# Modulation off TensorE's norm waits, a last tile inside the column sums, and two heads' values in one PSUM bank

## The chip, the cores and the metric

The kernel runs as one program on one core of a Trainium2 chip. The metric is the device time of one execution in microseconds (us); lower is better. A core has TensorE (PE, the matrix engine, with weight loads shown as PEld), VectorE (DVE), ScalarE (ACT), GpSimd (POOL), and SyncE (SP), which here issues the DMA transfers. Each engine works through its own queue in order, and engines wait for one another on semaphores.

## The reference, cut to what matters

Two blocks follow each other over 256 latent tokens of 1024 features. The first has two layers; in its first layer 256 context tokens run beside the latent ones (512 columns), and each layer is: feed-forward, mixer, feed-forward, each ended by a layer norm of the residual sum. Shift, scale and gate of each sublayer are columns of a modulation that is computed from two condition vectors.

```python
def adaln_modulation(cond, w_ada, b_ada):
    return jnp.split(jax.nn.silu(cond) @ w_ada + b_ada, N_MOD, axis=-1)      # 9 parts of 1024

def ffn_sublayer(x, shift, scale, gate, w_gu, w_down, g, b):
    y = swiglu(modulate(x, shift, scale), w_gu, w_down)                       # modulate: x * (1 + scale) + shift
    return deepnorm_residual(x, MACARON_WEIGHT * gate * y, g, b)              # layer_norm(ALPHA * x + y, g, b)

def first_block(x, c, ctx, c_ctx, ...):
    for layer in range(DEPTH):                                                # DEPTH = 2
        mods_lat = [m[:, None, :] for m in adaln_modulation(c, ada_w[layer], ada_b[layer])]
        mods_ctx = adaln_modulation(c_ctx, ada_w[layer], ada_b[layer])
        x = ffn_sublayer(x, *mods_lat[0:3], ...)                              # ctx likewise
        # layer 0: DeltaNet scan beside a convolution module; layer 1: grouped attention
        x = deepnorm_residual(x, mods_lat[5] * o_lat, ln_g[layer, 1], ln_b[layer, 1])
        x = ffn_sublayer(x, *mods_lat[6:9], ...)

def masked_softmax(s, mask): ...
def hybrid_layer(x, mem, ...):                                                # second block, two layers
    proj = rmsnorm(x, norm_g) @ w_in
    ya = moba_attention(qa, ka, va).reshape(b, s, 512) * jax.nn.silu(a_g)     # 8 heads of 64
    yb = dsa_attention(qb, kb, vb, qi, ki, wi).reshape(b, s, 512) * jax.nn.silu(b_g)   # 8 heads of 64
    ym = memory_attention(q, km, vm) * jax.nn.silu(m_g)                       # 4 heads of 128
    ...
```

At 256 tokens both masked branches come down to `p = masked_softmax(q k^T * scale, mask)` and `o = p v` over two blocks of 128 queries and up to 256 keys.

## The kernel before, in words

Tensors lie with features on the 128 partitions and tokens along the free dimension, in tiles of 128 features by 512 (later 256) tokens. A weight matrix is streamed from HBM through a ring of three slots by SP. ScalarE rounds each 128x512 half of a slot to a high part (L2238), VectorE takes the low part (L2484; in the second block every other one is GpSimd's, L2958), and each product of a weight tile with an activation tile is three matmuls: high by high (L1907), low by high (L1908), high by low (L1910). Activations are split in the same way by `dual`: ScalarE the high part (L2242), GpSimd (L2963) or VectorE (L2489) the low one.

`order()` writes out one order of all steps, by hand. Every engine's program walks through this list and issues the steps that are its own, so the list fixes the order within each queue. Work that is to lie beside other work is a generator: `pump` advances the first of `gens` by one step, and `linear` calls it after every fourth k-step by the pace in `pos["auto"]` (so many steps over so many pump points).

The modulation has 18 groups of 512 columns for each layer. After the first four, most are computed on VectorE by `ada_vec`: for each of eight chunks of a group's transposed weights one `tensor_tensor_reduce` for each condition (L2508, which the trace shows as a custom instruction and a read of its accumulator), with SP loading four chunks ahead. Lists are handed to each `ffn` as `early` (beside gate/up) and `late` (beside the down projection). Five groups go another way: (layer 0, 15), (0, 16), (1, 7), (1, 16) and (1, 17). For these `fill_load` has SP load eight 128x512 chunks unsplit at the start of a down or output projection; `fill` lets TensorE multiply them in fp32 (L1949) at fixed points of the norm that follows; ScalarE copies the row (`fill_row`), and `fill_turn` (L1955) and `ada_mod` turn it to columns afterwards.

A norm works as follows. `residual` (L2562) leaves tile k of the sum in `Xt[k]`; `Sums.add` has ScalarE square it (L2262) and adds tile and square to two accumulators, on GpSimd for the first seven tiles (L2967) and on VectorE for the last (L2519). `finish` has TensorE multiply each accumulator with a column of ones (`colsum`, L1972), a few small VectorE and ScalarE steps make mean and reciprocal root (L2526 to L2537, L2270), and `spread` (L1978) sends each back to all partitions. Then come `ln_sub` (L2580), `ln_mul` (L2586), `ln_mod` (L2591 and, for the context tokens, ScalarE's L2288) and `dual`, tile by tile. The `Norm` of five of these (after three feed-forwards and both mixers) feeds the next linear directly: `side_by_side` starts it with the first tile and lets the others follow. In these five, `norm.after` makes each tile's `dual` wait for the last filler. Where no filler is left, `fill` advances `fillers`, other linear work that a few norms have ready.

In the second block `attend` works through the heads by steps: at one step a pair's `scores`, later one head's `probs_turn` (TensorE transposes, ScalarE copies the result, L2431), and one head's `values` at the step after its turn. A head of 64 features uses 64 partitions of a bank:

```python
v = it["v"]
pe.matmul(o[:, 0:128], v[0], pt[:, 0:128], start=True, stop=True)
pe.matmul(o[:, 128:256], v[0], pt[:, 128:256], start=True, stop=False)
ins = pe.matmul(o[:, 128:256], v[1], pt[:, 256:384], start=False, stop=True)
```

(L2175 to L2177); `sink` then gates the head (L2919, 64x256) and splits it (L2242, L2489).

Of the kernel before, what the change touches and what calls it, by code (L numbers as in the profile page):

```python
# [10 lines left out]
ACTF = mybir.ActivationFunctionType  # L11
# [4 lines left out]
KD = D // 128  # L16
# [217 lines left out]
def build(nc, nch, W, PRM, CST, XT, MT, OUT, stage="all"):  # L234
    ctx = ExitStack()
    with ctx:
# [99 lines left out]
        def order():  # L336
# [10 lines left out]
            gens, later, trickle, filler, filled, fillers, lower = [], [], [], [], [], [], []  # L347
# [152 lines left out]
            class Sums:  # L500
                def __init__(self, n, both=True, need=()):
                    self.n, self.both, self.count = n, both, 0
                    self.s, self.q, self.p = list(need), list(need), list(need)

# [5 lines left out]
                def add(self, ap, need, last=False):  # L510
# [4 lines left out]
                    eng = "dve" if last else "pool"  # L515
# [124 lines left out]
            def fill_load(l, g, free):  # L640


                bank, bfree, bi = banks.get()
                for k in range(KD):
                    if not signals.at:
                        side.append([("ada_w", (l,), 128 * k, 128, 512 * g, 512, 0)])
                    yield "fill_load", l, g, k, pos["a"], free
                    pos["a"] += 1
                for k in range(KD):
                    filler.append(("fill", l, g, k, bank, bfree))  # L650
                filled[:] = [l, g, bank, bi]

# [13 lines left out]
            def fill_end():  # L666

                if not filled:
                    return
                l, g, bank, bi = filled  # L670
                filled.clear()
                row, rfree, ri = tmps.get()
                yield "fill_row", l, g, row, bank, rfree
                banks.give(bi, ("ada_row", l, g))

                def turned():
                    b, free, bi2 = banks.get()
                    yield "fill_turn", l, g, row, b, free
                    tmps.give(ri, ("ada_t", l, g))
                    yield "ada_mod", l, g, 2, b  # L680
                    banks.give(bi2, ("mod", l, g))

                later.append(turned)
# [35 lines left out]
            class Norm:  # L719
# [14 lines left out]
                def tile(self, k):  # L734
# [10 lines left out]
                    t = yield from dual(m[:, 0:n], XM[k][0][:, 0:n], XM[k][1][:, 0:n], self.read[k] + self.after)  # L745
# [17 lines left out]
            def next_norm(n, keep, sums, g, b, nxt):  # L763
                norm = Norm(n, keep, g, b, nxt)
                norm.after = [("fill", *filled[0:2], KD - 1)] if filled else []
                yield from norm.chain(sums)
                assert not filler
                later.append(fill_end)
# [20 lines left out]
            def ffn(f, n, xs, ms, ln, nxt, early=(), late=(), free=(), gap=None):  # L789
# [3 lines left out]
                if early:  # L793
                    slots = Rot([B(2 * KD * T + (KF + m) * T, T) for m in range(KF - 4, KF)])
                    for i in range(4):
                        slots.give(i, *free)
                    crow = [[B(2 * KD * T + (KF - 4 + 2 * s + h) * T, T) for h in range(2)] for s in range(2)]
# [2298 lines left out]
```

## Time and profile before

| | us |
|---|---|
| median of 3 runs | 2686.22 |
| lowest, highest | 2682.33, 2690.29 |
| profiled execution, its own time | 2689.78 |
| its span | 2688.0 |

The profile is one execution, taken by the hardware profiler. The span runs from the first to the last recorded instruction; the profiled execution's own time lies a little above it. "Granted clock" is the share of TensorE's full clock that the chip let it have; its mean over the span is 0.976. An fp32 matmul shows as two records in the trace, one on rounded (fp32r) or split operands as one. In a timeline row the first number is the start, the second the time from start to end of the instructions that were joined to one row, and the bracket the idle time of that engine before the row with what ended it.

### The profile page before, as it was taken

The page shows a single profiled execution, that of the slowest core. Times are in us where ns is not written, and L with a number is a line of the kernel's source. Part 1 is how long each engine was busy: PE and PEld are TensorE (multiplying, and loading weights), DVE is VectorE, ACT ScalarE, POOL GpSimd, SP SyncE. Part 2 cuts the span into 40 slices and gives each one's busy share as a digit, 9 for nine tenths or more (in the row PEclk, how much of TensorE's full clock was granted, in tenths as well). Part 3 has the DMA queues.
Part 4 walks back from the last instruction along what each step waited for, and adds up shares of the span by engine and source line. Part 5 has one row for each costly group of instructions (what it writes and reads, how often), then busy time and mean ns, then how long its engine had stood idle before and what let it go on. Part 6 is the DMA issues. An engine that isn't in the chain of part 4 may idle for free.

```text
span 2688.0 us, 42913 instructions
## 1 busy us (share of the span) xinstructions
PE 2550.3 (95%) x16408; PEld 2195.1 (82%) x16408; DVE 1721.6 (64%) x3368; ACT 1228.8 (46%) x2326; POOL 666.7 (25%) x604
## 2 busy tenths in 40 slices
PE   8999999997879999999999998999989999999998
PEld 5777787886767888887888887789989889888888
DVE  4786476898866676355654455665654577746666
ACT  4223324751253533324333225655545577555684
POOL 1101122003213111112111113021125533655335
PEclk9999999998979999999999999999989999999999
DMA  6554441220003454433443532336544444544434
GB/s 270 170 189 150 157 170 66 79 87 2 3 1 103 154 184 156 162 136 110 159 162 102 200 122 80 125 110 188 181 142 134 148 137 134 167 139 146 142 126 142
DMA packets 119035, 358.52 MB, mean 133 GB/s; under 512 B 13104, under 2 KB 15280, under 8 KB 118448
## 3 DMA queue, kind: packets, MB, share of 16 engines
q1 hardware_dynamic: 118832, 355.78, 39.7%
q8 instruction: 131, 2.15, 0.3%
q14 instruction: 72, 0.59, 0.1%
HBM read 354.68 MB, written 1.05 MB: 132 GB/s over the span
## 4 chain that ended last, share of the span: by engine, by line
PE 74%; DVE 9%; ACT 6%; issue 3%; DMA 3%; POOL 2%; SPq 1%; DVEq 0%; ACTq 0%; POOLq 0%
PE ps L1907 20%; PE ps L1910 20%; PE ps L1908 20%; DMA ring<-w_stream 3%; ACT spl L2238 2%; PE ps L1949 1%; DVE spl L2484 1%; DVE big L2700 1%; PE ps L1972 1%; PE ps L2150 1%; PE ps L1919 1%; DVE work L2508 1%; DVE big L2508 1%; PE ps L1921 1%; PE ps L1920 1%
## 5 line engine op out<-in xcount | busy, mean ns | idle before, releaser
L1907 PE MATMUL ps<-bigr,spl 128*128 128x256 f32 (+1 forms) x3880 | 1322.3, 341 | 46.6 <-DVE spl L2484 24.4
L1910 PE MATMUL ps<-bigr,spl 128*128 128x256 f32 (+1 forms) x3880 | 1303.2, 336 | 5.4 <-POOL bigr L2963 5.0
L1908 PE MATMUL ps<-bigr,spl 128*128 128x256 f32 (+1 forms) x3880 | 1300.5, 335 | 0.0
L2484 DVE TENSOR_TENSOR spl<-ring,spl 128x512 fp32r<-128x512 f32 x840 | 665.0, 799 | 625.6 <-ACT spl L2238 621.7
L2238 ACT ACTIVATE spl<-ring 128x512 fp32r<-128x512 f32 x1024 | 632.1, 627 | 775.5 <-PE ps L1910 558.9
L1907 PEld LDWEIGHTS ps<-bigr,spl 128*128 128x128 f32 x3880 | 740.0, 191 | 148.0 <-issue 30.9
L1910 PEld LDWEIGHTS ps<-bigr,spl 128*128 128x128 f32 x3880 | 739.5, 191 | 86.7 <-POOL bigr L2963 11.9
L1908 PEld LDWEIGHTS ps<-bigr,spl 128*128 128x128 f32 x3880 | 740.7, 191 | 74.6 <-issue 1.7
L2963 POOL TENSOR_TENSOR bigr<-work,bigr 128x512 fp32r<-128x512 f32 (+1 forms) x200 | 210.0, 1055 | 940.1 <-ACT bigr L2242 940.1
L2958 POOL TENSOR_TENSOR spl<-ring,spl 128x512 fp32r<-128x512 f32 x184 | 249.9, 1359 | 286.6 <-ACT spl L2238 286.2
L2242 ACT ACTIVATE bigr<-work 128x512 fp32r<-128x512 f32 (+2 forms) x240 | 123.3, 517 | 269.3 <-DVE work L2568 164.4
L2967 POOL TENSOR_TENSOR work<-work,X 128x512 f32<-128x512 f32 (+1 forms) x36 | 41.0, 1139 | 218.5 <-DVE X L2562 218.5
L2700 DVE SCALAR_TENSOR_TENSOR big<-big,prm 128x512 f32<-128x512 f32 x120 | 94.7, 830 | 0.0
L2568 DVE TENSOR_TENSOR work<-work,ps 128x512 f32<-128x512 f32 (+1 forms) x88 | 54.5, 620 | 47.1 <-PE ps L1910 32.9
L2508 DVE CUSTOM_DVE_ANT_0 big<-big,prm 128x512 f32<-128x512 f32 x108 | 82.5, 764 | 0.0
L2508 DVE CUSTOM_DVE_ANT_0 big<-big,small 128x512 f32<-128x512 f32 x108 | 82.5, 764 | 0.0
L2262 ACT ACTIVATE work<-X 128x256 f32<-128x256 f32 (+1 forms) x80 | 39.3, 497 | 86.3 <-DVE X L2562 74.4
L2967 POOL TENSOR_TENSOR work<-work 128x512 f32<-128x512 f32 (+1 forms) x50 | 64.5, 1289 | 54.7 <-ACT work L2262 54.7
L2508 DVE CUSTOM_DVE_ANT_0 work<-big,small 128x512 f32<-128x512 f32 x84 | 69.6, 829 | 0.0
L2508 DVE CUSTOM_DVE_ANT_0 work<-big,prm 128x512 f32<-128x512 f32 x84 | 64.5, 768 | 0.0
L1972 PEld LDWEIGHTS ps<-cst,work 128*128 128x128 f32 x240 | 35.3, 216 | 24.7 <-POOL work L2967 7.0
L1919 PE MATMUL ps<-spl,bigr 128*128 128x512 f32 (+1 forms) x128 | 52.4, 409 | 1.8 <-DVE spl L2484 1.0
(307 smaller groups left out, 2423.5 us busy)
## 6 DMA issues: line engine op xcount, KB each, us to landing
ring<-w_stream SPq DMA_DIRECT2D x512, 512.0 KB, 3.5
big<-w_stream SPq DMA_DIRECT2D x278, 256.0 KB, 3.3
big<-w_stream SPq DMA_DIRECT2D x16, 512.0 KB, 11.4
X<-x_t SPq DMA_DIRECT2D x2, 1024.0 KB, 13.9
cst<-consts SPq DMA_DIRECT2D x1, 1537.5 KB, 9.5
X<-mem_t SPq DMA_DIRECT2D x1, 1024.0 KB, 5.7
out_t<-X SPq DMA_DIRECT2D x8, 128.0 KB, 2.1
prm<-params SPq DMA_DIRECT2D x1, 252.5 KB, 2.7
```

What stands on the lines that cost most here:

```text
L1907: pe.matmul(out, hi, x[0], start=k == 0, stop=False)
L1908: pe.matmul(out, lo, x[0], start=False, stop=False)
L1910: finish(pe.matmul(out, hi, x[1], start=False, stop=k == nk - 1), tile, key if k == nk - 1 else None)
L1919: pe.matmul(outs[i], src[0][:, a:b], hi, start=k == 0, stop=False)
L2238: act.activation(hi_half(h), raw_half(h), ACTF.Copy).then_inc(*sig("hi", h))
L2242: act.activation(hi, raw, ACTF.Copy).then_inc(*sig("dhi", u))
L2484: dve.tensor_tensor(lo_half(h), raw_half(h), hi_half(h), SUB).then_inc(*sig("lo", h, by="lo_dve"))
L2508: ins = dve.tensor_tensor_reduce(slot if s == conds - 1 else wk[7 + j % 2], slot, crow[s][h], 1.0, start, MUL, ADD, col)
L2700: ins = dve.scalar_tensor_tensor(two(CF[m]), YP[m][:, :, j:j + 256], a, two(CF[m]), MUL, ADD)
L2958: pool.tensor_tensor(lo_half(h), raw_half(h), hi_half(h), SUB).then_inc(*sig("lo", h, by="lo_pool"))
L2963: pool.tensor_tensor(lo, raw, hi, SUB).then_inc(*sig("dlo", u, by="dlo_pool"))
L2967: ins = pool.tensor_copy(dst, src) if copy else pool.tensor_tensor(dst, dst, src, ADD)
```

## The change

1. The filler path is gone: `fill_load`, TensorE's `fill` step, `fill_row`, `fill_turn`, `fill_end`, `norm.after`, and the argument `gap`. Its five groups join the lists of `ada_vec`. The first feed-forward's late list gets (0, 15), the second's early list (0, 16), the third's early list (1, 7), and the fourth, which had none, an early list of (1, 16) and (1, 17), for one condition each, in slots of its own. `fill(n)` now only advances `fillers`, and `finish` calls it at other places.
2. `Sums.add` no longer adds the last tile and its square to the accumulators. `finish` hands them to `colsum` as further operands, and `colsum` loops over operands outside and 128-column pieces inside. This holds for every norm that uses `Sums`.
3. `values_two` computes two heads of a masked branch at one step, in turn, into the two halves of one bank's partitions; one `gate_out` and one `dual` of 128 rows follow. Heads with 128 features keep `values`.

```diff
     def add(self, ap, need, last=False):
 ...
-        eng = "dve" if last else "pool"
+        eng = "pool"
+        if last:
+            self.last, self.last_sq, self.sq_at = [(ap, need)], [(sq, [("sq", u)])], i
+            return
 ...
     def finish(self, count, eps, fills=(0, 0, 0)):
         if not self.both:
             yield from fill(fills[0])
-            c = yield from columns(n, [(accQ, self.q), (accS, self.p)])
+            c = yield from columns(n, [(accQ, self.q), (accS, self.p)] + self.last_sq)
+            sqs.give(self.sq_at, ("colsum", c[0]))
 ...
-        yield from fill(2)
-        yield "colsum", us, bs, [(accS, self.s)], n, sfree
-        yield from fill(1)
-        c = yield from columns(n, [(accQ, self.q)])
+        yield "colsum", us, bs, [(accS, self.s)] + self.last, n, sfree
+        c = yield from columns(n, [(accQ, self.q)] + self.last_sq)
+        sqs.give(self.sq_at, ("colsum", c[0]))
 ...
         mean = yield from spread(n, col[:, 0:nb], [("ln_mean", u)])
+        yield from fill(2)
+        yield "inverse", u, col[:, 8:8 + nb], col[:, 4:4 + nb]
         yield from fill(1)
-        yield "inverse", u, col[:, 8:8 + nb], col[:, 4:4 + nb]
         r = yield from root_spread(n, c)
         yield from fill(4)

-            t = yield from dual(m[:, 0:n], XM[k][0][:, 0:n], XM[k][1][:, 0:n], self.read[k] + self.after)
+            t = yield from dual(m[:, 0:n], XM[k][0][:, 0:n], XM[k][1][:, 0:n], self.read[k])

     def fill(n):
         for _ in range(n):
-            if filler:
-                yield filler.pop(0)
-            elif fillers:
+            if fillers:
                 yield from advance(fillers[0])

-    xs, ms = yield from ffn(0, T, ..., todo[0:8], todo[8:11], [("ada", 0, 3)], (0, 15))
+    xs, ms = yield from ffn(0, T, ..., todo[0:8], todo[8:12], [("ada", 0, 3)])
-    xs, ms = yield from ffn(1, T, ..., todo[13:19], todo[19:21], [("so", 7)], (1, 7))
-    xs, ms = yield from ffn(2, T, ..., todo[22:27], todo[27:30], [("down", 1, KD - 1)], (1, 16))
+    xs, ms = yield from ffn(1, T, ..., todo[12:19], todo[19:21], [("so", 7)])
+    xs, ms = yield from ffn(2, T, ..., todo[21:27], todo[27:30], [("down", 1, KD - 1)])
-    xs, tsum = yield from ffn(3, L, xs, ms, ("ln_g12", "ln_b12"), None)
+    xs, tsum = yield from ffn(3, L, xs, ms, ("ln_g12", "ln_b12"), None, todo[30:32], (), [("attn_out", KD - 1)])

     def colsum(u, b, squares, n, free):
-        for t in range(n // 128):
-            for i, (ap, need) in enumerate(squares):
-                w.all(need, done)
-                ins = pe.matmul(b[:, t:t + 1], ap[:, 128 * t:128 * t + 128], P("ones")[:, 0:1], start=i == 0, stop=i == len(squares) - 1)
+        for i, (ap, need) in enumerate(squares):
+            w.all(need, done)
+            for t in range(n // 128):
+                ins = pe.matmul(b[:, t:t + 1], ap[:, 128 * t:128 * t + 128], P("ones")[:, 0:1], start=i + t == 0, stop=i == len(squares) - 1, skip_group_check=True)

     # attend
-        if c:
+        if len(c) > 1 and c[0][0]["mask"]:
+            yield from values_two(c.pop(0), c.pop(0))
+        elif c and not c[0][0]["mask"]:
             yield from values(*c.pop(0))

+    def values_two(u, pair, b, free):
+        w.all(free, done)
+        for it, turned, _ in pair:
+            w.wait_ge(*done("ptc", turned))
+            w.all(it["vneed"], done)
+        for k, at, q0 in ((0, 0, 0), (0, 128, 128), (1, 256, 128)):
+            for it, _, pt in pair:
+                ins = pe.matmul(b[it["rows"], q0:q0 + 128], it["v"][k], pt[:, at:at + 128], start=k == 0, stop=at != 128)
+        ins.then_inc(*sig("av", u))

     def sink(o, t, m=m):
-        yield "gate_out", u, w[rows_, 0:L], o, G[m][rows_, :], [t, tG[m]] + free
+        yield "gate_out", u, w[:, 0:L], o, G[m], [t, tG[m]] + free
 ...
-            x = yield from dual(w[rows_, 0:L], Y[m][0][rows_, :], Y[m][1][rows_, :], [("gate_out", u)] + fl + f_mn, "dve")
+            x = yield from dual(w[:, 0:L], *Y[m], [("gate_out", u)] + fl + f_mn, "dve")
```

## Rows read from the trace of the kernel before

**Rows 1.** The page, part 1: busy time, share of the span, instructions of each engine.

```profile
PE 2550.3 (95%) x16408; PEld 2195.1 (82%) x16408; DVE 1721.6 (64%) x3368; ACT 1228.8 (46%) x2326; POOL 666.7 (25%) x604
```

**Rows 2.** The page, part 4: the chain that ended last, by engine.

```profile
PE 74%; DVE 9%; ACT 6%; issue 3%; DMA 3%; POOL 2%; SPq 1%; DVEq 0%; ACTq 0%; POOLq 0%
```

**Rows 3.** Timeline of TensorE in the norm after the first feed-forward.

```profile
...
426.90 0.95 PE L1972 MATMUL ps<-cst,work 128*128 128x1 f32 x8
...
428.68 1.02 PE L1949 MATMUL ps<-big,c 128*128 128x512 f32 x2
429.54 1.05 PE L1978 MATMUL ps<-cst,small 128*128 128x128 f32 x8
430.43 3.60 PE L1949 MATMUL ps<-big,c 128*128 128x512 f32 x8
434.88 0.47 PE L1907 MATMUL ps<-bigr,spl 128*128 128x512 f32 x1 [0.85 <-issue]
...
```

**Rows 4.** Timeline of VectorE in the same stretch.

```profile
423.32 0.88 DVE L2562 SCALAR_TENSOR_TENSOR X<-ps,small,X 128x256 f32<-128x256 f32 x2 [1.03 <-PE ps L1910]
...
428.88 1.28 DVE L2580 TENSOR_TENSOR X<-X,ps 128x512 f32<-128x512 f32 x2
430.63 0.69 DVE L2586 TENSOR_TENSOR X<-X,ps 128x512 f32<-128x512 f32 x1 [0.47 <-PE ps L1978]
...
```

**Rows 5.** Timeline of ScalarE there, and in the odd layer's norm.

```profile
...
434.15 0.63 ACT L2242 ACTIVATE bigr<-work 128x512 fp32r<-128x512 f32 x1 [2.20 <-PE ps L1949]
...
1790.78 0.72 ACT L2242 ACTIVATE bigr<-work 128x256 fp32r<-128x256 f32 x2 [4.58 <-PE ps L1949]
...
```

**Rows 6.** Windows: busy time of PE, PEld, DVE, ACT, POOL, granted clock, DMA.

```profile
...
423.00:435.00 12.00, 11.09 (x51) 6.57 (x50) 8.77 (x22) 2.38 (x5) 3.21 (x7) 1.00 0.01 1
...
866.00:1080.00 214.00, 213.39 (x944) 176.34 (x943) 150.91 (x307) 85.27 (x144) 34.55 (x27) 1.00 0.48 158
...
1635.50:1639.00 3.50, 3.14 (x29) 3.06 (x28) 0.36 (x2) 1.27 (x5) 0.00 (x0) 0.99 0.91 356
1639.00:1642.20 3.20, 3.20 (x18) 3.20 (x17) 1.05 (x2) 1.56 (x4) 1.13 (x2) 0.50 0.01 3
...
2009.80:2014.50 4.70, 4.69 (x20) 4.41 (x21) 1.39 (x4) 2.07 (x5) 3.66 (x5) 0.51 0.16 42
...
```

**Rows 7.** Timeline of TensorE: the second of two column sums in the odd layer.

```profile
...
1636.91 1.05 PE L1972 MATMUL ps<-cst,work 128*128 128x1 f32 x8 [0.36 <-ACT small L2266]
...
```

**Rows 8.** Timeline of TensorE: behind a filler load's burst; a filler row turned.

```profile
...
1119.20 0.47 PE L1907 MATMUL ps<-bigr,spl 128*128 128x512 f32 x1 [0.92 <-DVE spl L2484]
...
1633.08 1.05 PE L1955 MATMUL ps<-cst,work 2*128 2x2 f32 x8
...
```

**Rows 9.** Timeline of TensorE: values of one head.

```profile
...
2217.34 0.43 PE L2175 MATMUL ps<-big 128*64 128x128 f32 x2
2217.61 0.38 PE L2176 MATMUL ps<-big 128*64 128x128 f32 x2
2217.82 0.38 PE L2177 MATMUL ps<-big 128*64 128x128 f32 x2
...
```

**Rows 10.** Groups by line, TensorE: busy us, mean ns, idle before and releasers.

```profile
...
L2175 PE MATMUL ps<-big 128*64 128x128 f32 x64 | 13.6, 293 | 6.0 <-ACT big L2431 6.0
...
```

**Rows 11.** Timeline of TensorE: decay gates, alternating the halves of a bank.

```profile
...
660.57 1.95 PE L2027 MATMUL ps<-work,cst 128*64 128x256 f32 x16
...
```

**Rows 12.** Groups by line, VectorE, 866 to 1080 (second feed-forward, gate/up).

```profile
L2484 DVE TENSOR_TENSOR spl<-ring,spl 128x512 fp32r<-128x512 f32 x78 | 65.3, 843 | 53.4 <-ACT spl L2238 52.9
L2508 DVE CUSTOM_DVE_ANT_0 big<-big,small 128x512 f32<-128x512 f32 x24 | 17.9, 744 | 0.0
...
L2508 DVE DVE_READ_ACCUMULATOR2_ANT small<- 128x1 f32 x96 | 7.5, 79 | 0.0
...
```

**Rows 13.** Groups by line, TensorE, 95 to 280 (first feed-forward, gate/up).

```profile
L1907 PE MATMUL ps<-bigr,spl 128*128 128x512 f32 x245 | 97.7, 399 | 13.9 <-DVE spl L2484 13.9
...
```

**Rows 14.** Timeline of TensorE: column sums after the fourth feed-forward.

```profile
...
2002.50 0.58 PE L1972 MATMUL ps<-cst,work 128*128 128x1 f32 x2 [6.77 <-POOL work L2967]
...
```

More of the change, by code:

```diff
@@ L346, in order @@
             arows = Rot([arow[:, 0:512], arow[:, 512:1024]])
-            gens, later, trickle, filler, filled, fillers, lower = [], [], [], [], [], [], []
+            gens, later, trickle, fillers, lower = [], [], [], [], []
             def new():
@@ L503, in __init__ @@
                     self.s, self.q, self.p = list(need), list(need), list(need)
+                    self.last, self.last_sq = [], []
                 def acc(self, eng, dst, src, copy, need):
@@ L638, in ada_vec @@
                         yield CUT
[L640 to L651, printed above, removed]
             def rest():
@@ L787, in layer_norm, with ffn @@
                 return [[x] for x in xs], following
-            def ffn(f, n, xs, ms, ln, nxt, early=(), late=(), free=(), gap=None):
+            def ffn(f, n, xs, ms, ln, nxt, early=(), late=(), free=()):
                 l, j = f // 2, f % 2
@@ L793, in ffn @@
                 if early:
-                    slots = Rot([B(2 * KD * T + (KF + m) * T, T) for m in range(KF - 4, KF)])
+                    at_, rows = (2 * KD * T + (2 * KF - 4) * T, 2 * KD * T + (KF - 4) * T) if n == T else (19456, 27904)
+                    slots = Rot([B(at_ + m * T, T) for m in range(4)])
                     for i in range(4):
                         slots.give(i, *free)
-                    crow = [[B(2 * KD * T + (KF - 4 + 2 * s + h) * T, T) for h in range(2)] for s in range(2)]
+                    crow = [[B(rows + (2 * s + h) * T, T) for h in range(2)] for s in range(2)]
                     gens.append(ada_vec(2 * f, early, slots, crow, free, None))
@@ L838, in ffn @@
                     yield "sqrt_table",
-                if gap:
-                    yield from fill_load(*gap, [("up", f, KF - 1)])
                 gate = yield from gate_cols(l, 2 + 6 * j, 0.5)
@@ L880, in conformer_norm @@
                 us = new()
-                yield "colsum", us, bs, [(accS, sums.s)], T, sfree
-                u, b, bi, col, cfree, ci = yield from columns(T, [(accQ, sums.q)])
+                yield "colsum", us, bs, [(accS, sums.s)] + sums.last, T, sfree
+                u, b, bi, col, cfree, ci = yield from columns(T, [(accQ, sums.q)] + sums.last_sq)
+                sqs.give(sums.sq_at, ("colsum", u))
                 pos["cf_sums"] = ("colsum", u)
@@ L1287, in values, with values_two @@
                     banks.give(bi, t)
+                def values_two(first, second):
+                    pair = [(it, u, pt) for it, (u, pt, _) in (first, second)]
+                    b, free, bi = banks.get()
+                    u = new()
+                    yield "values_two", u, pair, b, free
+                    for _, (_, _, pti) in (first, second):
+                        PT.give(pti, ("av", u))
+                    t = yield from first[0]["sink"](b[:, 0:L], ("av", u))
+                    banks.give(bi, t)
                 a, c, slots, lag = [], [], [], 1
@@ L1877, in store @@
                 sp.dma_start(OUT[:, k, 0:L], Xt[k][:, 0:L]).then_inc(*sig("stored", k, n=16))
-            run({f.__name__: f for f in (start, load, ada_load, cond_load, fill_load, load_memory, store)})
+            run({f.__name__: f for f in (start, load, ada_load, cond_load, load_memory, store)})
             w.wait_ge(*done("stored", KD - 1))
@@ L1942, in ada_raw @@
                 finish(ins, tile, ("ada", l, g) if k == KD - 1 else None)
-            def fill(l, g, k, bank, free):
-                if k == 0:
-                    w.all(free, done)
-                    w.wait_ge(*done("fill_in", l, g, KD - 1))
-                a = 96 + 4 * k
-                pe.matmul(bank, c4[:, a:a + 128], B((KD + k) * T, T), start=k == 0, stop=k == KD - 1).then_inc(*sig("fill", l, g, k))
-            def fill_turn(l, g, row, bank, free):
-                w.wait_ge(*done("ada_row", l, g))
-                w.all(free, done)
-                for q in range(4):
-                    ins = pe.matmul(bank[:, 2 * q:2 * q + 2], row[0:2, q * 128:(q + 1) * 128], P("ident")[0:2, 0:2], start=True, stop=True)
-                ins.then_inc(*sig("ada_t", l, g))
             def ada_turn(l, gs, row, bank, free):
@@ L2253, in ada_row @@
                 act.activation(row[rows, :], bank[rows, :], ACTF.Copy).then_inc(*sig("ada_row", l, g))
-            def fill_row(l, g, row, bank, free):
-                w.wait_ge(*done("fill", l, g, KD - 1))
-                w.all(free, done)
-                act.activation(row[0:2, :], bank[0:2, :], ACTF.Copy).then_inc(*sig("ada_row", l, g))
             def square(u, sq, ap, need):
```

52 lines of the change are left out of this document (11 added, 41 removed).

## The prediction

> **What bounds the kernel now.** I read the page first. TensorE is busy for 95% of the span and VectorE for 64% [rows 1], and in the chain of waits that ended last TensorE holds 74% [rows 2]. So time is gained only where TensorE stands still, computes something that can go, or runs at the lower of its two clocks. The timelines show three such places, which the change touches: the waits in the norms, in which TensorE multiplies filler rows and column sums while ScalarE and VectorE work out a mean and a root [rows 3 to 5]; stretches at granted clock 0.50 (1.2 GHz) [rows 6]; and small fp32 products in the second block [rows 9 to 11].
>
> In the norm after the first feed-forward the residual of the last tile starts at 423.32 and ends near 424.20 [rows 4]; the next linear starts on TensorE at 434.88 [rows 3]. The last filler group, eight records and 3.60 us, starts at 430.43, and ScalarE's first split of the new tiles waits 2.20 us for its end, to 434.15 [rows 3, 5]. Three other norms have this shape; the fifth, in the odd layer, waits 4.58 us [rows 5].
>
> **The change, part by part** (minus is a gain).
>
> *Fillers out of the norms.* First the chain at full clock. VectorE's two additions go. The four matmuls (eight records, 0.95 us) over the last tile can follow its residual at once, those over the accumulated squares and the last square come after, so at some 0.85 from one to the next the second sum ends at 424.20 + 3 x 0.85 = 426.8 instead of 426.90 + 0.95 = 427.85. The root's spread loses the filler pair that stood before it (428.68 to 429.54), but VectorE reaches its first multiply only after two subtractions (1.28 us): mean spread, reciprocal, subtractions, 429.35 in place of 430.63 [rows 3, 4]. The 2.20 us wait of the split is gone. Together the linear starts near 431.4: -3.5 us in each of four norms. In the odd layer the pair and the longer wait give -3.9.
>
> I don't expect the clock to stay up for that. Today it is 1.00 all through this wait, 423 to 435 [rows 6], with filler matmuls between the sums [rows 3]. After the change it holds column sums, spreads and idle time only. The trace has such a stretch in small: from 1635.5 on two column sums, the second of them after 0.36 us of idle [rows 7], and dense work again behind them. The clock is 0.99 up to 1639 and then 0.50 up to 1642.2, although TensorE has no gap there [rows 6]. After the longer stop that ends at 2009.8 it stays at 0.51 for 4.7 us of dense work [rows 6]. So in each norm I take a fall while the last sums run, near 426.3. The rest of the sums and both spreads, 0.95 and 1.05 us a piece, then take twice as long, which eats some 2.2 of the 3.5 (-1.3 left), and the next linear runs about 5.2 us at half speed, of which half is lost: +2.6. Net +1.3 in four norms, **+5.2**; in the odd layer, whose wait is shorter, -3.9 + 1.0 + 1.4 = **-1.5**. Bounds: -3.5 and -3.9 with the clock up (-17.9 in all); +4 each (+20) if the half-speed stretch doubles.
>
> The Trainium skill ("TensorE: Matmul & The Clock Gate", Why this matters for your kernels) tells the reader to avoid TensorE's long idle gaps between bursts of matmuls, since these lower the clock. By that rule it would stay up here, as no idle gap would exceed some 2 us; [rows 6, 7] show a fall after 0.36 us of idle, so I give it only the chance of rival 1.
>
> *What else the fillers cost.* Turning a filler row to columns takes eight records and 1.05 us on TensorE [rows 8], five times; one stands ahead of an idle stretch. -4 x 1.05 = **-4.2** (bounds -5.3, 0). Each filler group came as a burst of eight 256 KB loads in the down projection; behind one, linears wait 0.92 us for a split [rows 8]. Five such gaps stand behind the bursts, 0.9 us each, 4.4 in all; I take **-3.5** (bounds -4.4, 0), since other loads remain.
>
> *The same columns on VectorE.* Three groups for two conditions and two for one make 64 more products with row sum. In the second feed-forward's gate/up one takes 744 ns and its read 79, a tile split 843 [rows 12]. Between two pump points lie four k-steps, 12 matmuls at 0.226 us (213.39 / 944, [rows 6]), 2.71 us. VectorE owes in that time 2 x 0.822 for a step, 0.843 for a split and 0.17 for its share of the gating: 2.66 when a step comes at every point. With 51 steps over 60 points today it owes 2.41, after the change, with 59, 2.63: under 2.71, barely. In the first feed-forward, with 67 over 60, it owes 2.85, an excess of 60 x 0.14 = 8.4, and there TensorE waits 13.9 us for splits [rows 13], while in the second it idles for 0.6 us in all (214.00 - 213.39, [rows 6]). I take **+2** for the second, +0.5 for the first's down projection (27 to 35 steps over 36 points, no norm beside them), 0.2 for the third (43 to 51) and 0.7 for the fourth (19, one condition each): **+3.4**, bounds 0 and +14, as in the first. This work was in no queue that ends a norm, and SP's loads for it are asked for at pump points, when their buffers have long been read, so no weight load waits behind them.
>
> *The last tile as operand.* Where the sums stand in norms other than the five, four to eight records are added and one or two VectorE additions leave. In the conformer's, the memory's and the final norm a little goes each way, and no row prices it: eight more records of 0.12 (0.95 / 8, [rows 3]) in each, against a VectorE wait of the same size: 0, bounds -4 and +4. After the fourth feed-forward the wait of 6.77 us for the last tile of the following sums [rows 14] gets four more records (0.24 each at the lower clock), and three filler linears whose tile splits stand ahead of VectorE's first subtraction now follow the mean: **+2.5** (bounds 0, +5).
>
> *Two heads in one bank.* A head's three products start 0.22 us apart [rows 9], 0.66 in all; 32 heads make 21.1 us. The pair writes partitions 0 to 63 and 64 to 127 in turn. The kernel has a row for that: the decay gates alternate the halves of a bank, 16 records of 256 columns in 1.95 us [rows 11], 0.12 each, while a head's two records of 128 columns take 0.22, so 256 columns alone would take 0.22 a record: half the time. I take the full overlap for 16 pairs, 16 x 0.66 = **-10.6** (bounds 0, -13.6, which is all of [rows 10]'s first line's busy time). And values waited 6.0 us in nine places for ScalarE's copy of the turned probabilities [rows 10]; the first head of a pair was the one that found it late, and now both run when the second is copied, one slot later: **-4** (bounds 0, -6.0). One gating and one split of 128 rows in place of two of 64 relieve VectorE, which is not the bound there: 0.
>
> The Trainium skill speaks against this part: the same page ("TensorE: Matmul & The Clock Gate", Part 3, Packing small matmuls) says that a weight load overlaps a running matmul only where the row group differs, and here both heads use all rows. By that the pair would gain nothing, -10.6 would be 0, and the sum 10.6 higher; the 1.95 us in [rows 11], all with the same rows, speak against it. It is in rival 2.
>
> **Sum:** 5.2 - 1.5 - 4.2 - 3.5 + 3.4 + 0 + 2.5 - 10.6 - 4 = -12.7. The profiled execution took 2689.78 (span 2688.0 and 1.8 around it), so it would be 2677.1; the median of the runs shown is 3.6 lower, 2686.22, and I carry the difference to it: **2673.5 us**.
>
> **Rivals.**
> 1. The clock stays up in the five waits: -17.9 in place of +3.7, 21.6 less, **2652**. For it: no long idle gap. Against it: [rows 6, 7].
> 2. The pairs don't overlap, and the wait for the turned copy only moves to the second head: 14.6 less gain, partly made up by fewer instructions, some 2: **2686**. For it: each head's copy still comes at ScalarE's pace. Against it: [rows 11].
> 3. VectorE becomes the bound of the second feed-forward as it is of the first: +14 in place of +2, **2685.5**. For it: 2.63 of 2.71. Against it: the average stays under.
> 4. Slower: half clock in all five norm waits for long. If the fall comes before the sums, all of them and the spreads take twice as long (4.5 us in place of 2.2, so the chain loses 1.0), and if dense work then runs 10 us at 1.2 GHz, half of that is lost: +6.0 each, five make +30 in place of +3.7, and 2673.5 + 26.3 = **2700**. It makes the kernel slower from a net 3.3 us a wait on ((12.7 + 3.7) / 5). For it: a fall in every one. Against it: dense work regained the clock in 3.2 and 4.7 us [rows 6].
>
> **How the numbers follow.** Forecast 0.54 (own range 2664 to 2684), rival 1 0.15, rival 2 0.13, rival 3 0.08, rival 4 0.10. A measurement can tell 0.3% from no change, 8.1 us: faster means under 2678.2. Of the forecast's own range some 0.7 lies there (0.38), with rival 1 0.53, and a little of 2 and 3 where other terms do better: 0.56. Slower than 2694.3 needs rival 4 or the upper bounds of several unknown terms: 0.10. Range 2653 to 2692: a tenth below (rival 1 with luck) and a tenth above.
>
> **What would show it.** Right: granted clock 0.50 inside 423 to 440 and its like; the next linear about 10 us after the last; no filler or turning rows; six value matmuls in some 0.7 us with no wait for ScalarE's copy; TensorE's waits for splits in the second feed-forward under 4 us. Wrong: clock 1.00 through the norms (2652), the pairs at 1.3 us (2686), or waits for splits of over 10 us.

## The result, and the profile after

The changed kernel took 2650.05 us (median of 4 runs, 2646.86 to 2655.46) against 2685.01 (4 runs): ratio 0.9869, 95% interval 0.9852 to 0.9886, some 35 us faster. Two later series gave 0.9894 (0.9876 to 0.9911) and 0.9890 (0.9877 to 0.9904), 28 to 30 us. The forecast was 2673.5, 12.7 us under before, with a range down to 2653: the direction was right, the size was less than half of it, by the later series too.

First the page after: busy time, granted clock in 40 slices, and the chain of waits.

```profile
PE 2511.1 (95%) x16400; PEld 2181.7 (82%) x16400; DVE 1736.7 (66%) x3441; ACT 1217.2 (46%) x2307; POOL 666.2 (25%) x604
...
PEclk9999998999899999999999998999999999999999
...
PE 70%; DVE 11%; ACT 6%; DMA 5%; issue 4%; POOL 2%; SPq 0%; DVEq 0%; ACTq 0%; POOLq 0%
```

TensorE lost 39 us of busy time, VectorE gained 15 [rows 1]; TensorE's share of the chain fell from 74% to 70% and VectorE's rose from 9% to 11% [rows 2].

Next TensorE in the norm after the first feed-forward, which answers to [rows 3] (the line numbers have moved: L1931 is the column sum, L1937 the spread, L1880 the next linear).

```profile
419.68 0.95 PE L1931 MATMUL ps<-cst,work 128*128 128x1 f32 x8
420.81 1.05 PE L1931 MATMUL ps<-cst,X 128*128 128x1 f32 x8 [0.18 <-DVE X L2520]
421.72 2.74 PE L1931 MATMUL ps<-cst,work 128*128 128x1 f32 x16
424.32 3.76 PE L1937 MATMUL ps<-cst,small 128*128 128x128 f32 x16
430.21 0.79 PE L1880 MATMUL ps<-bigr,spl 128*128 128x512 f32 x1 [2.13 <-ACT bigr L2205]
430.81 0.63 PE L1881 MATMUL ps<-bigr,spl 128*128 128x512 f32 x1
```

And the windows of that stretch, which answer to [rows 6] (busy time of PE, PEld, DVE, ACT, POOL, granted clock, DMA share, GB/s).

```profile
419.80:422.50 2.70, 2.52 (x24) 2.43 (x23) 1.81 (x8) 0.63 (x1) 0.00 (x0) 1.00 0.00 0
422.50:430.20 7.70, 5.58 (x27) 5.29 (x26) 3.84 (x9) 1.53 (x3) 3.06 (x6) 0.51 0.00 1
430.20:435.90 5.70, 5.55 (x12) 3.97 (x13) 5.59 (x9) 2.98 (x5) 3.85 (x3) 0.50 0.10 17
436.50:440.00 3.50, 3.50 (x18) 2.88 (x17) 2.95 (x5) 2.51 (x5) 1.29 (x1) 1.00 0.17 69
```

The reader is to see three things. The fillers are gone. The clock is 1.00 while the first sums run, 0.51 during the rest of the wait, and still 0.50 for the first 5.7 us of dense work. And yet the linear starts 10.5 us after the sums begin, where before it started 11.8 us after the first filler (423.12 to 434.88).

Last a pair of heads in the timeline, which answers to [rows 9], and then the group of its line L2140, which answers to [rows 10].

```profile
2182.84 0.88 PE L2140 MATMUL ps<-big 128*64 128x128 f32 x12
2183.65 0.55 PE L2120 MATMUL ps<-cst,big 128*128 128x128 f32 x3
```

```profile
L2140 PE MATMUL ps<-big 128*64 128x128 f32 x192 | 14.0, 280 | 1.6 <-ACT big L2389 1.5
```

One pair takes 0.81 us from its first start to what follows. Before, a single head took 0.80 from its first start (2217.34, [rows 9]) to the next instruction, whose row in the trace of before is:

```profile
2218.14 0.55 PE L2161 MATMUL ps<-cst,big 128*128 128x128 f32 x3
```

To see where the time went I cut each trace at the same matmuls of the linears (the first product of a weight tile, counted from the start; each trace has 4008), and compared the stretches. "Measured" is the mean of three traces of the changed kernel against the mean of two with the code of before in that stretch: the trace of before and that of the kernel with the pairs alone (below); for the pairs, of before alone.

| term | forecast, us | measured, us |
|---|---|---|
| pairs of heads (overlap, waits) | -14.6 | -19.2 |
| five norm waits, with the linear behind | +3.7 | -2.6 |
| load bursts (three down projections) | -3.5 | -5.8 |
| turning rows, and VectorE's products in the other stages behind the norms | -0.8 | +0.4 |
| other norms and sums, the scan among them | +2.5 | -3.2 |
| first gate/up (nothing changed there) | 0 | -1.3 |
| sum | -12.7 | -31.7 |

The row on other norms and sums is mostly the scan (-3.6), and that is not shown to be of the change. The scan's length goes with the time that the clock is at 0.50 inside it: 61 us in the trace of before (a scan of 212.2 us), 51 in the other with the same code (207.7), 44 in the changed kernel's three (206.1 to 206.5). But two kernels that add the last tile on VectorE as before (the groups alone, and the one without the last tile, both below) had 44 us too (205.7 and 205.9), and two traces of the best version, one kernel, had 51 and 41 (208.7 and 206.0).

### The profile page after: what moved, and what is told of

Read it like the earlier page. It is cut to its first block, busy times and chain, and to the rows that moved or that the text cites. A ratio compares the mean times of both kernels' runs of the same rounds, so it can differ in the third digit from the quotient of the medians.

```text
span 2645.4 us, 42880 instructions
## 1 busy us (share of the span) xinstructions
PE 2511.1 (95%) x16400; PEld 2181.7 (82%) x16400; DVE 1736.7 (66%) x3441; ACT 1217.2 (46%) x2307; POOL 666.2 (25%) x604
## 3 DMA queue, kind: packets, MB, share of 16 engines
HBM read 355.20 MB, written 1.05 MB: 135 GB/s over the span
## 4 chain that ended last, share of the span: by engine, by line
PE 70%; DVE 11%; ACT 6%; DMA 5%; issue 4%; POOL 2%; SPq 0%; DVEq 0%; ACTq 0%; POOLq 0%
PE ps L1880 19%; PE ps L1883 19%; PE ps L1881 19%; DMA ring<-w_stream 5%; ACT spl L2201 2%; DVE work L2466 2%; DVE big L2466 2%; PE ps L1931 1%; DVE spl L2442 1%; DVE big L2658 1%; PE ps L2109 1%; PE ps L1892 1%; PE ps L1937 1%; PE ps L1894 1%; PE ps L1893 1%
## 5 line engine op out<-in xcount | busy, mean ns | idle before, releaser
L1880 PE MATMUL ps<-bigr,spl 128*128 128x256 f32 (+1 forms) x3880 | 1326.0, 342 | 50.9 <-DVE spl L2442 22.5
L1880 PEld LDWEIGHTS ps<-bigr,spl 128*128 128x128 f32 x3880 | 741.8, 191 | 151.4 <-DVE spl L2442 29.0
L1883 PEld LDWEIGHTS ps<-bigr,spl 128*128 128x128 f32 x3880 | 741.4, 191 | 85.8 <-POOL bigr L2921 10.2
L2205 ACT ACTIVATE bigr<-work 128x512 fp32r<-128x512 f32 (+1 forms) x224 | 116.8, 524 | 256.9 <-DVE work L2526 166.0
L2466 DVE CUSTOM_DVE_ANT_0 big<-big,small 128x512 f32<-128x512 f32 x128 | 97.4, 761 | 0.0
L2466 DVE CUSTOM_DVE_ANT_0 big<-big,prm 128x512 f32<-128x512 f32 x128 | 97.4, 761 | 0.0
L2466 DVE CUSTOM_DVE_ANT_0 work<-big,small 128x512 f32<-128x512 f32 x96 | 78.6, 818 | 0.0
L2466 DVE CUSTOM_DVE_ANT_0 work<-big,prm 128x512 f32<-128x512 f32 x96 | 74.4, 775 | 0.0
L1931 PEld LDWEIGHTS ps<-cst,work 128*128 128x128 f32 x304 | 41.4, 207 | 16.1 <-POOL work L2925 7.7
L1931 PE MATMUL ps<-cst,work 128*128 128x1 f32 x304 | 40.6, 255 | 14.0 <-POOL work L2925 7.5
```

Of the source, the lines that this page charges most:

```text
L1880: pe.matmul(out, hi, x[0], start=k == 0, stop=False)
L1883: finish(pe.matmul(out, hi, x[1], start=False, stop=k == nk - 1), tile, key if k == nk - 1 else None)
L1931: ins = pe.matmul(b[:, t:t + 1], ap[:, 128 * t:128 * t + 128], P("ones")[:, 0:1], start=i + t == 0, stop=i == len(squares) - 1, skip_group ...
L2205: act.activation(hi, raw, ACTF.Copy).then_inc(*sig("dhi", u))
L2466: ins = dve.tensor_tensor_reduce(slot if s == conds - 1 else wk[7 + j % 2], slot, crow[s][h], 1.0, start, MUL, ADD, col)
```

## The experiments

Times are medians; ratios are against runs of the kernel before on the same chip.

**The changed kernel again** (two series).

> The changed kernel once more, for a second trace and a closer ratio. Theory: the trace of the changed kernel was shorter than that of before by 42.6 us, of which 35 stand in the medians; the part that repeats is the pairs (19.5 us in the second block), 4.7 for the turning rows, 5.2 for the load bursts, and some 1.2 us in the scan for VectorE's two additions; ratio 0.987, some 2650 us. Rival: the 6.3 us that the scan and the 3.7 that the memory's sums in the odd layer gained are of the change too, and come again in this trace.

> The changed kernel a third time, as the base of this call: ratio 0.988, some 2652 us.

2656.44 and 2654.84 us; ratios 0.9894 and 0.9890, a little less gain than was expected. The pairs came again within 0.1 us in every trace; the norms scattered by up to 2.9 us each (-1.9 to +1.0 in the one after the second feed-forward). The -1.9 is in the second trace; TensorE there at the begin of the sums and at the linear's start, and the windows:

```profile
1223.16 0.95 PE L1931 MATMUL ps<-cst,work 128*128 128x1 f32 x8
1232.01 0.79 PE L1880 MATMUL ps<-bigr,spl 128*128 128x512 f32 x1 [2.13 <-ACT bigr L2205]
```

```profile
1223.20:1228.60 5.40, 5.14 (x44) 4.86 (x43) 2.76 (x12) 0.93 (x2) 0.00 (x0) 1.00 0.00 0
1228.70:1232.00 3.30, 1.18 (x6) 0.88 (x5) 2.80 (x6) 1.23 (x2) 0.00 (x0) 0.50 0.02 5
1232.00:1235.50 3.50, 3.36 (x7) 2.27 (x8) 3.43 (x5) 2.35 (x4) 2.56 (x2) 0.50 0.00 0
```

Here the clock falls 5.5 us after the sums begin, and the linear starts 8.9 us after them; in the first norm above it was 2.9 and 10.5.

In the scan the three traces are 1.2 to 1.6 us shorter than that of the pairs alone, but the two kernels with the last tile on VectorE are shorter too (2.0 and 1.8), and the kernel with the last tile alone is 0.6 longer: neither the theory's 1.2 us for VectorE's two additions nor the rival's scan is shown. The memory's sums gained some 2 us in one trace and nothing in the other two against it, so the rival fell there too.

**The pairs alone, and all but the pairs.**

```diff
-        if c:
-            yield from values(*c.pop(0))
+        if len(c) > 1 and c[0][0]["mask"]:
+            yield from values_two(c.pop(0), c.pop(0))
 ...
```

> The kernel before with two heads' values in one bank and nothing else of the change. Theory: a pair replaces two groups that took 0.80 us each from the first start to what follows by one of 0.81, and the waits for ScalarE's copy go: -19.5 us, some 2665.5. As the prediction sized it: -14.6, 2670. Rival (no overlap of the halves, only waits and the row of small instructions): -4 to -8, 2677 to 2681.

> The changed kernel with each masked head's values, gating and split by itself as before. Theory: the pairs' 19.5 us come back, some 2669.5. If the parts help one another less: 2664.

Alone 2663.18, ratio 0.9931 (0.9915 to 0.9948): -18.5 us by the ratio, so the rival fell. All but the pairs: 2673.35, 0.9962 (0.9949 to 0.9975): -10.2, that is 18 less than with them. Within these intervals the pairs are worth what the stages show, and independent of the rest.

**The pair's products head by head.**

```diff
-        for k, at, q0 in ((0, 0, 0), (0, 128, 128), (1, 256, 128)):
-            for it, _, pt in pair:
+        for it, _, pt in pair:
+            for k, at, q0 in ((0, 0, 0), (0, 128, 128), (1, 256, 128)):
```

> The changed kernel with the pair's six products issued head by head (three into the lower half of the partitions, then three into the upper), all else the same: one step, one bank, one gating. Theory: the alternation of the halves is what overlaps; without it a pair takes some 1.4 us in place of 0.81, 16 x 0.6 = +9.6 us, some 2660. Rival: the gain of the pairs is the waits and the entry into each group, not the overlap: within 2 us of the changed kernel, 2650.

2659.32, ratio 0.9904 (0.9888 to 0.9920), by its time not to be told from the changed kernel (0.9894 on the same chip). The trace tells more. Its timeline and its group of the pair's line:

```profile
2187.94 1.14 PE L2140 MATMUL ps<-big 128*64 128x128 f32 x12
2189.01 0.55 PE L2120 MATMUL ps<-cst,big 128*128 128x128 f32 x3
```

```profile
L2140 PE MATMUL ps<-big 128*64 128x128 f32 x192 | 18.3, 281 | 1.3 <-ACT big L2389 1.3
```

Head by head a pair takes 1.07 us, alternating 0.81; two heads apart took 2 x 0.80 = 1.60. So alternation gives 0.26 a pair, 16 x 0.26 = 4.2 us (3.2 in the stages), and 0.53 a pair, 8.5 us, comes as soon as the two heads stand next to each other. That part is overlap as well, as the single records of these three groups show. In all three a head's six records start within 0.60 us of each other, at the same spacing; what differs is when the second head starts: 0.007 us after the first where they alternate, 0.275 where it is issued behind the first, which then still has half its records to start. 0.80 + 0.007 and 0.80 + 0.275 are the two times. The expected loss of 9.6 was too large, as it took head by head for no overlap, and the rival's 2 too small.

**The last tile as an operand, alone.** The kernel before with `colsum`, `Sums.add` and `finish` of the change, the fillers left in.

> The kernel before with the last tile and its square as operands of the column sums and nothing else; the fillers stay, and the tiles' splits go on waiting for the last of them. Theory: in these five waits TensorE itself is the bound from the last linear to the last filler, so 16 more records of 0.11 us add 1.8 us in each of four norms and 0.9 in the odd one; 1.5 go in the scan, where VectorE's two additions stood on the chain, and 0.8 at the end: +5, some 2689. Rival: the shorter chain to the mean is what counts, with or without fillers: -1 a norm and the same elsewhere, -7, 2677.

2697.72, ratio 1.0038 (1.0025 to 1.0050): 10 us slower, twice the theory's 5 and against the rival. TensorE in the norm after the first feed-forward (L1956 are fillers, L1979 sums, L1985 spreads), and the windows there:

```profile
424.11 1.88 PE L1956 MATMUL ps<-big,c 128*128 128x512 f32 x4
425.83 0.95 PE L1979 MATMUL ps<-cst,work 128*128 128x1 f32 x8
426.64 1.03 PE L1979 MATMUL ps<-cst,X 128*128 128x1 f32 x8
427.53 1.10 PE L1956 MATMUL ps<-big,c 128*128 128x512 f32 x2
428.47 2.90 PE L1979 MATMUL ps<-cst,work 128*128 128x1 f32 x16
431.23 2.05 PE L1985 MATMUL ps<-cst,small 128*128 128x128 f32 x8
```

```profile
424.00:431.00 7.00, 7.00 (x39) 5.52 (x38) 1.81 (x8) 0.63 (x1) 0.00 (x0) 0.86 0.00 0
431.00:436.00 5.00, 5.00 (x19) 3.97 (x20) 2.15 (x5) 0.30 (x1) 3.09 (x6) 0.51 0.02 7
```

TensorE stands still nowhere from 424 to 436, so 16 more records lengthen the wait; and the clock falls inside it, although TensorE is busy for all of those 12 us. Where it fell a norm's stage grew by 4.8 us (after the first two feed-forwards), where it stayed by 1.5 (the two others with 512 columns).

**The groups on VectorE alone.** The changed kernel with the sums and the heads of before.

> The changed kernel with the accumulators taking the last tile as before and each head's values by itself: only the fillers' groups have moved to VectorE. Theory: -4.7 for the turning rows, -5.5 for the load bursts, +4 for VectorE's work in the gate/up stages, and in the norms the clock falls as in the changed kernel, with the sums one VectorE addition and more later than there, +1.5 to +2 in four and 0 in the odd one: about +1, 2685. Rival (the norms gain from the fillers' going alone, as the split no longer waits): -8 or more, under 2676.

2675.98, 0.9962 (0.9948 to 0.9975): -10. The two kernels without pairs, with and without the last tile, have one ratio. The bursts' stages and the turning rows behind four norms came as in the changed kernel; the norms gave +0.9, -0.8, +0.9, +0.4 and -1.7, in sum -0.3. The theory (2685) missed by its norms, +6 to +8. The rival's number (under 2676) came, but not by its reason: the norms gained next to nothing.

**Something dense in the waits.** The changed kernel with products of constants in the five waits, for which nobody waits.

```diff
+    def warm(u, b, free):
+        w.all(free, done)
+        pe.matmul(b, P("ident"), cst[:, 0:512], start=True, stop=True).then_inc(*sig("warm", u))
 ...
```

> The changed kernel with five products of constants (fp32, 128x512, two records of 0.45 us each, nobody waits for the result) in each of the five norm waits: one between the two column sums, one behind the mean's spread, three behind the root's spread. Theory: the granted clock falls in these waits because nothing dense runs there, and dense work costs the following linear 2.1 us; with these the clock stays at 1.00 or falls later, and each wait is worth -1 to -2: -4 to -8 against the changed kernel, 2646 or less. Rival: they only lengthen TensorE's queue in the wait (0.9 us a piece, two of them on the chain): +2 to +5.

> The same with seven: one ahead of the sums as well, and four behind the root's spread, much as the fillers stood before. Theory: the clock stays at 1.00 throughout, but the chain is longer by 1 to 1.8 us than with five: 0 to -5 against the changed kernel. Rival: as for five, +4 to +8.

2660.20 with five, ratio 0.9907 (0.9892 to 0.9921), and 2658.40 with seven, 0.9899 (0.9884 to 0.9913): no better than the changed kernel. With five the clock still fell in four of the five waits. With seven it stayed up in four, as the windows of the first norm show, and those three norms and the odd one took 1.4 us less than before the change. In the fifth, after the third feed-forward, it fell, with TensorE busy for all of the time, and that norm took 2.6 us more; its windows stand behind those of the first.

```profile
422.50:430.20 7.70, 7.70 (x49) 6.00 (x49) 3.44 (x11) 0.89 (x2) 3.06 (x6) 1.00 0.01 3
430.20:435.90 5.70, 5.70 (x22) 3.89 (x21) 5.63 (x9) 4.15 (x8) 3.10 (x3) 1.00 0.00 0
```

```profile
1595.70:1600.90 5.20, 5.20 (x35) 4.12 (x33) 1.81 (x8) 0.63 (x1) 0.00 (x0) 1.00 0.00 0
1600.90:1607.70 6.80, 6.80 (x26) 5.76 (x27) 1.90 (x6) 0.30 (x1) 0.00 (x0) 0.50 0.00 0
```

Besides, the second feed-forward's gate/up grew by 7.9 us over before, where the changed kernel's grows by 2.4. TensorE waits there for VectorE's splits, 6.0 us with seven products (the first group shown in the next part); why longer than without the products isn't shown, as the 1.4 us of earlier start can't make up 5.5.

**One group moved off the second gate/up; a second off the first; with and without the products.**

```diff
-    ffn(0, ..., todo[0:8], todo[8:12], ...)          # 67 steps over 60 points, 35 over 36
+    ffn(0, ..., todo[0:7], todo[7:12], ...)          # 59 and 43 (where both are moved)
-    ffn(1, ..., todo[12:19], todo[19:21], ...)       # 59 over 60, 19 over 36
+    ffn(1, ..., todo[12:18], todo[18:21], ...)       # 51 and 27 (where one or both are moved)
```

> The changed kernel with one group of the modulation moved from the second feed-forward's gate/up (59 steps over 60 pump points) to its down projection (19 to 27 over 36). Theory: the gate/up stage, which the changed kernel made 3.5 us longer than its turning row explains, is bound there by VectorE; with 51 steps it loses that again: -3 to -5 against the changed kernel, some 2650 where that takes 2654. Rival: those microseconds are the half-speed clock behind the norm and stay.

> That with the seven constant products in each of the five norm waits. Theory: in the kernel with seven products the clock stayed up and norms gained 2.3 us each where it did, but the gate/up stage behind gave 5.3 back, as VectorE's queue sets its end; with one group less there the gain stays: -7 to -10 against the changed kernel, 2644 to 2647. Rival: the products cost the chain what the clock gives: no better than with the group moved alone.

> The kernel with the moved group, and a second one moved, from the first feed-forward's gate/up (67 steps over 60 pump points to 59) to its down projection (35 to 43 over 36), without the constant products. Theory: the 14.5 us for which TensorE waits there for VectorE's splits are the excess of 67 over 60 steps; they fall to some 3, and the down projection pays 3: -8 more, 2642. Rival: the waits come from the weight stream's start and stay: no change against the kernel with one group moved.

> Both moved groups and the seven constant products. Theory: the parts add: some 2636 to 2639. Rival: the products gain nothing beside the moved groups, 2642.

> The best version a second time: ratio 0.9845 as before, 9 to 12 us under the changed kernel.

2647.68 (ratio 0.9862, 0.9845 to 0.9878) with one group moved; 2654.20 (0.9888, 0.9873 to 0.9903) with the products beside it; **2642.61 (0.9845, 0.9830 to 0.9859)** with both groups moved; 2646.97 (0.9857, 0.9836 to 0.9878) with the products too. Again, both moved: 2640.74 (0.9838, 0.9824 to 0.9851). This is the best version, 42 to 44 us under before and 14 under the changed kernel on the same chip (0.9890). TensorE's waits ahead of the linears' first products: second gate/up (860 to 1080) with seven products and no group moved, then with one group moved and no products; first gate/up (90 to 285) of the changed kernel, then of the best.

```profile
L1896 PE MATMUL ps<-bigr,spl 128*128 128x512 f32 x311 | 122.2, 393 | 6.0 <-DVE spl L2462 6.0
```

```profile
L1880 PE MATMUL ps<-bigr,spl 128*128 128x512 f32 x320 | 125.4, 392 | 0.0
```

```profile
L1880 PE MATMUL ps<-bigr,spl 128*128 128x512 f32 x259 | 102.5, 396 | 14.5 <-DVE spl L2442 14.5
```

```profile
L1880 PE MATMUL ps<-bigr,spl 128*128 128x512 f32 x278 | 109.4, 393 | 2.7 <-DVE spl L2442 2.2
```

A step of VectorE's work taken off a gate/up stage that is bound by it comes back in full: in all six traces with one group less there, the second's stage ended at -1.2, its turning row, in place of +2.4. The first gate/up gave some 14 us in both traces of the best version against those of the changed kernel, and the down projection took 5.9 and 3.4 of it back; by the medians the second group brought 5 us, where 8 were expected. The constant products showed no gain in any version; beside the moved groups, too, the clock fell in three of the ten waits that have them.

**Without the last tile as operand.**

> The changed kernel, with the last tile and its square added to the accumulators by VectorE as before. Theory: at full clock the operand form ends the second sum some 1 us earlier, but its 8 to 16 added records run at half clock in part, so it is worth 0.3 to 0.5 a norm: +1 to +3 against the changed kernel. Rival: the chain as the prediction counted it, 1 us in each of five norms and 1 each in the scan and at the end: +6 to +7.

> The best version (two groups moved to down projections) with the last tile added by VectorE as before. Theory: +1 to +3 against the best version, 2644. Rival: +6.

2649.73, 0.9874 (0.9861 to 0.9888), beside the changed kernel's 0.9890 (0.9877 to 0.9904); and 2643.46, 0.9848 (0.9830 to 0.9865), beside the best version's 0.9838. One difference has either sign, both intervals overlap, and the expected loss of 1 to 3 us came in the second alone: with the fillers gone that part is worth nothing that these runs can tell.

## Why the prediction was wrong

**The five norm waits (forecast +3.7, measured -2.6) are the largest miss.** The mechanism was there: the clock fell in every one of them, in all three traces. In the first norm the numbers also came close. The fall came 2.9 us after the sums began (forecast 3.2), the wait got 1.2 us shorter (1.3), the half-speed work behind it cost 2.2 (2.6), together +1.0 (+1.3) in the first trace. What failed is the step that took this one fall for all five. In the second and third feed-forwards' norms of that trace it came 4.6 and 5.3 us after the begin of the sums, the linear started 2.5 and 2.7 us earlier, and the half-speed work took 2.0 and 1.6 of it back; in the odd layer 3.5 and 1.5. Over the three traces the five waits got 11.7 us shorter (forecast 8.1), and the half-speed work cost 9.1 (11.8). The fall's moment varies from norm to norm and from run to run, from 2.1 to 5.5 us after the begin of the sums in the twelve waits with 512 columns. Where it fell at 2.1 the linear started at 11.3, where it fell at 5.5 at 8.9: a later fall leaves more of the sums and spreads at full clock. The first norm read +1.0, +1.0 and -0.6 in three traces of one kernel. Why the fall comes when it does isn't settled here.

The advice of the Trainium skill ("TensorE: Matmul & The Clock Gate", Why this matters for your kernels) to avoid long idle gaps between bursts of matmuls, since these lower the clock, doesn't account for these waits: in the first norm it fell ahead of the one idle time that is over 0.2 us, and in the kernel with the last tile alone with TensorE busy without a gap. Rival 1, by which the clock stays up, was wrong in its mechanism, although its 2652 us lies near the result: that is luck.

**The pairs (-14.6, measured -19.2): right in direction, priced from the wrong row.** I took the distance between two products, 0.22, times three for a head, 0.66. The same rows held the better price: from a head's first product to the next instruction was 0.80, 1.60 for two. The full overlap that I took is what came, alternating 0.26 and standing side by side 0.53 a pair: 0.79, 12.6 us in all for a forecast of 10.6. The idle time ahead of the values fell from 6.0 [rows 10] to 1.6, -4.4 for a forecast of -4. Some 2 us more were in no term: in the same stretches TensorE's 96 transposes took 10.4 us from each start to the next, idle time left out, in place of 12.3, and why isn't settled. The rule on weight loads (the Trainium skill, "TensorE: Matmul & The Clock Gate", Part 3, Packing small matmuls), that they overlap a running matmul only where the row group differs, doesn't hold here as the prediction read it: with both heads on the same rows, the second's first load starts 0.006 us after the first's, and a pair takes 0.81 where one head takes 0.80. Rival 2 fell with it.

**The bursts (-3.5, measured -5.8).** I held something back because other loads remain. Nothing remained: the gaps of 1.00, 0.64, 0.92 and 0.58 us in the first two down projections are all gone, and so is that of 1.27 in the third. Two of them in the trace of before:

```profile
313.29 0.47 PE L1907 MATMUL ps<-bigr,spl 128*128 128x512 f32 x1 [1.00 <-DVE spl L2484]
1494.64 0.47 PE L1907 MATMUL ps<-bigr,spl 128*128 128x512 f32 x1 [1.27 <-DVE spl L2484]
```

And the forecast's own bound, -4.4, counted idle time alone: the three stages got 2.2, 2.1 and 1.6 us shorter, some 0.28 more for each gap than the idle time before its row.

**VectorE's products (+2 in the second feed-forward, measured 2.4 + 1.2 = 3.6 beside its turning row; +0.7 in the fourth, measured 0.7).** The sum of 2.63 against 2.71 us between pump points called this stage on the brink, and it was: four other kernels with the same 59 steps (without the pairs, head by head, the groups alone, without the last tile) show it 3.5 to 5.0 us longer, not 2.4. The turning rows gave 1.1 to 1.2 us each behind the four norms where they lay on the path. Rival 3 was half right: VectorE did become the bound there, at 3.6 us and not 14; with the seven products that stage waited 6.0 us for splits.

**The last tile (0 and +2.5).** The layer norm after the fourth feed-forward cost 2.1 in the mean of three traces, near the forecast, but that is not shown to be the last tile's: they read -0.2, +3.2 and +3.2, and the three kernels that add it on VectorE read +1.3, +2.0 and -0.3. The part was not neutral by itself: 10 us slower with the fillers in, nothing with them out. The prediction counted its gain on the chain (the second sum 1.05 us earlier) within the norms and never asked who bounds the wait.

Rival 4, the slower end, lacked its condition: dense work had the clock back within 7 us in each of the five, and the waits themselves were shorter than before.

## What to carry to other kernels

Price an edit that merges two short groups by the distance from a group's first instruction to whatever follows it, not by the spacing within. Before work is moved to an engine, add up what that engine owes between two points of the pace: at 97% of the time (2.63 of 2.71 us) the stage was already lost by 3.6 us, and moving one group to a stage with room gave that back at once. A wait is shortened only on the engine that bounds it: the same edit cost 10 us with the fillers in and nothing that could be told with them out. And read a stage from several traces before naming its cause: one of the gains here, the scan's, came as well in kernels without the part that it was put down to.

## What the runs showed of the hardware that was not expected

The granted clock fell to 0.5 while TensorE was busy without a gap, on sums of one column, spreads and a few wide fp32 products (12.00 us busy of 12.00, 424 to 436, and once more with the seven products, 6.80 of 6.80). Two heads' small products, written to the two halves of a bank's partitions, ran side by side: 0.81 us for both, 0.80 for one. And a single stage's reading of the clock differs between executions of the same code by up to 2.9 us a norm and 4.5 us in the scan, so one pair of traces showed 42.6 us where the medians show 28 to 35. The medians carry some of that luck too: of the changed kernel's 13 runs the three with a mean granted clock of 0.973 took 2646.9 to 2651.6 us, the five with 0.969 or 0.970 took 2652.9 to 2660.3, and two of the three stand among the four of the first series.
